# Differential attention: one mixed probability matrix per head, and the gate product between its steps

**Profile.** How to read it: one execution, slowest core, us unless ns; L and a number is a source line. 1 busy time by engine, 2 the same in 40 slices (tenths; PEclk the granted TensorE clock), 3 DMA queues, 4 the chain that set the end, 5 groups by cost and what they waited for, 6 DMA issues and landing times.

```text
span 1791.2 us, 22313 instructions
## 1 busy us (share of the span) xinstructions
PE 1666.0 (93%) x8724; PEld 1239.7 (69%) x8724; DVE 830.8 (46%) x1517; ACT 618.0 (35%) x1045; POOL 488.5 (27%) x284
## 2 busy tenths in 40 slices
PE   6999998999998999999899998899988998999897
PEld 6886886334336867896678886577866785688576
DVE  6675643121217547124563442654576615444454
ACT  3432452000113345132551233542233623533452
POOL 0330000000013350131801343322335243534624
PEclk9999999999999999999999999999999999899999
DMA  7763555999983220121211225512325031143522
GB/s 250 256 214 116 187 218 221 414 391 411 401 326 119 93 96 1 50 84 48 71 48 51 81 82 201 197 48 91 107 71 188 25 113 51 68 140 95 211 89 88
DMA packets 90657, 269.21 MB, mean 150 GB/s; under 512 B 5568, under 2 KB 9920, under 8 KB 83904
## 3 DMA queue, kind: packets, MB, share of 16 engines
q1 hardware_dynamic: 90560, 267.86, 41.0%
HBM read 266.80 MB, written 1.05 MB: 150 GB/s over the span
## 4 chain that ended last, share of the span: by engine, by line
PE 79%; DVE 10%; ACT 4%; issue 3%; POOL 2%; DMA 1%; POOLq 0%; SPq 0%; ACTq 0%; DVEq 0%
PE bank L390 11%; PE bank L392 11%; PE bank L391 11%; PE bank L774 6%; PE bank L502 6%; PE bank L928 5%; PE bank L477 3%; PE bank L794 3%; PE bank L749 2%; PE bank L1023 2%; PE bank L1025 2%; PE bank L1024 2%; PE bank L805 2%; PE bank L433 2%; PE bank L432 2%
## 5 line engine op out<-in xcount | busy, mean ns | idle before, releaser
L390 PE MATMUL bank<-split_ring,h_hi 128*128 128x512 f32 (+2 forms) x896 | 346.7, 387 | 12.3 <-DVE h_lo L1602 5.1
L392 PE MATMUL bank<-split_ring,h_lo 128*128 128x512 f32 (+2 forms) x896 | 343.0, 383 | 0.0
L391 PE MATMUL bank<-split_ring,h_hi 128*128 128x512 f32 (+2 forms) x896 | 342.9, 383 | 0.0
L2436 POOL TENSOR_TENSOR split_ring<-weights_qt_kt,split_ring 128x2048 fp32r<-128x2048 f32 (+2 forms) x34 | 145.8, 4290 | 457.6 <-ACT split_ring L1069 438.9
L1069 ACT ACTIVATE split_ring<-weights_qt_kt 128x2048 fp32r<-128x2048 f32 (+2 forms) x86 | 159.6, 1858 | 180.7 <-DMA weights_qt_kt<-in_w_in 97.1
L390 PEld LDWEIGHTS bank<-split_ring,h_hi 128*128 128x128 f32 x896 | 170.2, 190 | 45.6 <-issue 6.6
L392 PEld LDWEIGHTS bank<-split_ring,h_lo 128*128 128x128 f32 x896 | 170.0, 190 | 31.8
L391 PEld LDWEIGHTS bank<-split_ring,h_hi 128*128 128x128 f32 x896 | 170.4, 190 | 31.2 <-issue 0.5
L2403 POOL TENSOR_TENSOR small<-small 128x1 f32<-128x1 f32 (+3 forms) x53 | 55.3, 1044 | 341.9 <-DVE small L1567 161.1
L1069 ACT ACTIVATE head_rows<-bank 128x512 f32<-128x512 f32 (+2 forms) x95 | 48.9, 530 | 271.0 <-PE bank L392 85.0
L928 PE MATMUL bank<-v,probs 128*128 128x128 f32 x960 | 141.9, 289 | 0.0
(11 more groups left out here) (306 smaller groups left out, 2854.5 us busy)
## 6 DMA issues: line engine op xcount, KB each, us to landing
weights_qt_kt<-in_w_in SPq DMA_DIRECT2D x72, 1024.0 KB, 5.1
weights_qt_kt<-in_w_up_flat SPq DMA_DIRECT2D x16, 2048.0 KB, 11.8
weights_qt_kt<-in_w_down_flat SPq DMA_DIRECT2D x16, 2048.0 KB, 11.4
weights_qt_kt<-in_w_gate_flat SPq DMA_DIRECT2D x16, 2048.0 KB, 9.7
weights_qt_kt<-in_w_ada SPq DMA_DIRECT2D x12, 2048.0 KB, 8.1
weights_qt_kt<-in_w_br SPq DMA_DIRECT2D x12, 1024.0 KB, 7.5
weights_qt_kt<-in_w_kv SPq DMA_DIRECT2D x8, 1024.0 KB, 5.1
weights_qt_kt<-in_w_out SPq DMA_DIRECT2D x8, 1024.0 KB, 5.1
```

The source lines that it names most:

```text
L390: nc.tensor.matmul(out, h_hi, w_hi[:, c, :], start=(kt == 0), stop=False)
L391: nc.tensor.matmul(out, h_hi, w_lo[:, c, :], start=False, stop=False)
L392: mm = nc.tensor.matmul(out, h_lo, w_hi[:, c, :], start=False, stop=(kt == KT_D - 1))
L2436: g.tensor_tensor(k.split_ring[:, slot, 0:n], k.pool6[:, slot * SLOT:slot * SLOT + n], k.split_ring[:, slot, HALF:HALF + n].bitcast(F32), ...
```

**Old kernel.**

- time, median of 3 runs: 1789.83 us (1789.66 to 1793.69)
- profiled execution, its own time: 1793.15 us
- its span in the trace: 1791.2 us
- PE, PEld busy: 1666.0 (93%), 1239.7 (69%)
- DVE, ACT, POOL busy: 830.8 (46%), 618.0 (35%), 488.5 (27%)
- shares of the chain that ended last: PE 79%, DVE 10%, ACT 4%, issue 3%, POOL 2%

**Reference program.**

```python
def diff_attend(q, k, v, lam, scale):
    s = jnp.einsum('bqhmd,bkhmd->bhmqk', q, k).astype(jnp.float32) * scale
    p = jax.nn.softmax(s, axis=-1)
    a = (p[:, :, 0] - lam * p[:, :, 1]).astype(v.dtype)
    return jnp.einsum('bhqk,bkhv->bqhv', a, v)

def diff_finish(o, subln_g, lam_init):
    o = rms_norm_2(o, subln_g) * (1.0 - lam_init)
    return o.reshape(o.shape[:-2] + (DIFF_WIDTH,))
# in merge_branches:  ... + sigmoid(g_diff) * ((o_diff * silu(z_diff)) @ w_br_l[2])
```

**Modification.** Per query tile and head, both score products of the head's two halves go to two neighbouring banks (S0/S1 or G0/G1), one maximum is taken over both, two exps follow, and VectorE forms the first one plus (-lambda * sum1 / sum2) times the second. That one matrix is transposed, copied and multiplied by the values; the output step scales by 1/sum1. The gate product is cut into units of three matmuls, which stand between the steps of the attention (in layer 1 the first half of it stays ahead). The conditioning products stand at other steps. In layer 0 the query heads of tiles 2 and 3 are turned inside the loop. The low parts of the gate's weights are made by GpSimd, except the first in layer 1. The norm's gain is applied when the gated rows' transposes are read, no longer by GpSimd to the gate. Silu, the norm's powers and the gating of all tiles come after the last pair, and GpSimd waits for the gating before it splits one of the next weights.

```diff
@@ -152,11 +153,14 @@
             else:
                 for part, c0 in zip("kvq", (C_NAK, C_NAV, C_NAQ) if branch == "na" else (C_DK, C_DV, C_DQ)):
                     add_split((branch, l, part), c0, 512, branch, l, part, 3)
-                add_split(("z", l, b), C_Z + 512 * b, 512, "z", l, b, 3)
-            if branch == "diff":
-                if l + 1 < LAYERS:
+                if branch == "diff" and l + 1 < LAYERS:
                     add_conditioning(l + 1, range(4))
-                add_conditioning(l, range(4, 6))
+                    add_conditioning(l, range(4, 6))
+                src = cols(win, C_Z + 512 * b, 512)
+                after.append((("z", l, b, "s0"), src[:, 0:KT_S, :], ("first", "z", l, b)))
+                if branch == "diff" and l + 1 == LAYERS:
+                    add_conditioning(l, range(4, 6))
+                after.append((("z", l, b, "s1"), src[:, KT_S:KT_D, :], ("z", l, b, 3)))
             for half in range(2):
                 add_split(("gm", l, b, half), C_GM + 1024 * b + 512 * half, 512, "gm", l, b, half, 3)
...
@@ -196,7 +206,23 @@
 def conditioning_steps(l):
 
     todo = [(l + 1, n) for n in range(4)] if l + 1 < LAYERS else []
-    return {4 * i + 3: step for i, step in enumerate(todo + [(l, 4), (l, 5)])}
+    return dict(zip((0, 1, 2, 3, 5, 7) if todo else (-1, 1), todo + [(l, 4), (l, 5)]))
+
+
+GATE_UNITS = [{10: 6, 11: 5, 12: 5, 13: 6, 14: 5, 15: 5}, {3: 2, 4: 2, 5: 2, 6: 1, 7: 1}]
+
+
+def gate_unit(l, n):
+
+    pair, rest = divmod(n, 2 * KT_D)
+    part, rest = divmod(rest, KT_D)
+    tile, c = divmod(rest, KT_S)
+    return tiles_of(l, "q")[2 * pair + tile], part, c
+
+
+def head_pairs(l):
+
+    return [(t, h) for t in tiles_of(l, "q") for h in range(UNITS // 2)]
...
@@ -523,7 +552,11 @@
 
 
         wt = weights(("ada", l, n), KT_D, 512)
-        bank = k.bank_of["ada", l, n] = (split_bank if l == 0 and n < 4 else gemm_bank)(k.ada_rows_ready, l, n)
+        if l == 0 and n < 4:
+            bank = split_bank(k.ada_rows_ready, l, n)
+        else:
+            bank = use("O0" if (l, n) == (LAYERS - 1, 5) else "O1", k.ada_rows_ready, l, n)
+        k.bank_of["ada", l, n] = bank
         for c in range(2):
             for g in range(4):
...
@@ -943,11 +978,82 @@
                     turn(n)
                 if n >= 1:
                     values(n - 1)
-                if branch == "diff":
-                    if n in conditioning_steps(l):
-                        conditioning(*conditioning_steps(l)[n])
-                    if n - 1 in conditioning_steps(l) and conditioning_steps(l)[n - 1][0] > l:
-                        turn_conditioning(*conditioning_steps(l)[n - 1])
+
+        def paired_attention():
+
+            todo = head_pairs(l)
+
+            def scores(n):
+                t, h = todo[n]
+                keys = 512 if t >= 2 else TOK
+                if h == 0:
+                    wait(k.heads_turned, "diff", l, "q", t, 0)
+                banks = [use(bank, k.pair_mixed, l, t, h) for bank in PAIR_BANKS[n % 2]]
+                for j in range(2):
+                    rows = slice(64 * j, 64 * j + 64)
+                    mm = nc.tensor.matmul(banks[j][:, 0:keys], k.qt[rows, h, P * t:P * t + P], k.kt[rows, h, 0:keys],
+                                          start=True, stop=True)
+                mm.then_inc(k.scores_done.sem, k.scores_done.step("diff", l, t, h))
+
+            def turn(n):
+                t, h = todo[n]
+                wait(k.pair_mixed, l, t, h)
+                transposes(("p", "diff", l, t, h), [k.pair_probs[:, n % 2, P * c:P * c + P] for c in range(4 if t >= 2 else 2)],
+                           (k.probs_turned, "diff", l, t, h), bank="T0")
+
+            def values(n):
+                t, h = todo[n]
+                wait(k.probs_turned, "diff", l, t, h)
+                bank = k.bank_of["pv", "diff", l, t, h] = use("O0", k.pair_out, l, t, h)
+                last = 3 if t >= 2 else 1
+                for c in range(last + 1):
+                    mm = nc.tensor.matmul(bank[:, 0:P], k.pair_probs_t[:, n % 2, P * c:P * c + P], k.v[:, c, P * h:P * h + P],
+                                          start=(c == 0), stop=(c == last))
+                mm.then_inc(k.pv_done.sem, k.pv_done.step("diff", l, t, h))
+
+            def gate_units(first, count):
+
+                for unit in range(first, first + count):
+                    t, part, c = gate_unit(l, unit)
+                    kt = KT_S * part + c
+                    if kt == 0:
+                        k.bank_of["z", l, 2, t] = use("T1" if t % 2 == 0 else "O1", k.z_copied if t < 2 else k.z_read, l, 2, t)
+                    bank = k.bank_of["z", l, 2, t]
+                    w_hi, w_lo = split_weights(("z", l, 2, "s%d" % part), 512)
+                    h_hi, h_lo = (side[:, kt, P * t:P * t + P] for side in (k.h_hi, k.h_lo))
+                    nc.tensor.matmul(bank, h_hi, w_hi[:, c, :], start=(kt == 0), stop=False)
+                    nc.tensor.matmul(bank, h_hi, w_lo[:, c, :], start=False, stop=False)
+                    mm = nc.tensor.matmul(bank, h_lo, w_hi[:, c, :], start=False, stop=(kt == KT_D - 1))
+                    if (t, kt) == (3, KT_S - 1):
+                        mm.then_inc(k.gemm_done.sem, k.gemm_done.step("first", "z", l, 2))
+                    if kt == KT_D - 1:
+                        mm.then_inc(k.gemm_done.sem, k.gemm_done.step("z", l, 2, t))
+
+            units = 0
+            if l + 1 == LAYERS:
+                conditioning(*conditioning_steps(l)[-1])
+                gate_units(0, KT_D)
+                units = KT_D
+            for t in tiles_of(l, "q"):
+                if l + 1 == LAYERS or t < 2:
+                    turn_heads("diff", "q", t)
+            scores(0)
+            for n in range(len(todo) + 1):
+                if n + 1 < len(todo):
+                    scores(n + 1)
+                if n >= 1:
+                    values(n - 1)
+                if n in conditioning_steps(l):
+                    conditioning(*conditioning_steps(l)[n])
+                if l + 1 < LAYERS and n in (5, 6):
+                    turn_heads("diff", "q", n - 3)
+                if n in GATE_UNITS[l]:
+                    gate_units(units, GATE_UNITS[l][n])
+                    units += GATE_UNITS[l][n]
+                if n < len(todo):
+                    turn(n)
+                if n - 2 in conditioning_steps(l) and conditioning_steps(l)[n - 2][0] > l:
+                    turn_conditioning(*conditioning_steps(l)[n - 2])
 
         for b, branch in enumerate(BRANCHES):
...
@@ -1002,11 +1108,15 @@
                 for t in tiles_of(l, "kv"):
                     turn_heads(branch, "k", t)
                 project(branch, "q", "q")
-                gate_product()
-                for t in tiles_of(l, "q"):
-                    turn_heads(branch, "q", t)
-                wait(k.heads_turned, branch, l, "q", 3, 0)
-            attention(branch)
+                if branch == "na":
+                    gate_product()
+                    for t in tiles_of(l, "q"):
+                        turn_heads(branch, "q", t)
+                    wait(k.heads_turned, branch, l, "q", 3, 0)
+            if branch == "diff":
+                paired_attention()
+            else:
+                attention(branch)
 
             def turn_branch():
...
+                if n >= 2:
+                    wait(k.turned, "p", "diff", l, *pairs[n - 2])
+                for j in range(2):
+                    wait(k.max_ready, "diff", l, t, h, j)
+                    at = 2 * (n % 2) + j
+                    bank = k.banks[PAIR_BANKS[n % 2][j]][:, 0:keys]
+                    ins = activate(k.pair_probs[:, n % 2, 0:keys] if j == 0 else bank, bank, ACT.Exp,
+                                   bias=k.nmax[:, at:at + 1], scale=k.q_rstd[:, t, 2 * h + j:2 * h + j + 1],
+                                   accum_out=k.psums[:, at:at + 1])
+                ins.then_inc(k.pair_probs_ready.sem, k.pair_probs_ready.step(l, t, h))
+
+            def pair_turned(n):
+                t, h = pairs[n]
+                keys = 512 if t >= 2 else TOK
+                wait(k.turned, "p", "diff", l, t, h)
+                if n >= 2:
+                    wait(k.pv_done, "diff", l, *pairs[n - 2])
+                activate(k.pair_probs_t[:, n % 2, 0:keys], k.bank_of["p", "diff", l, t, h][:, 0:keys], ACT.Copy)\
+                    .then_inc(k.probs_turned.sem, k.probs_turned.step("diff", l, t, h))
+
             if branch == "diff":
+                wait(k.merged, l, b - 1, 1, 3)
+                for n in range(len(pairs) + 1):
+                    if n < len(pairs):
+                        pair_exp(n)
+                    if n >= 1:
+                        pair_turned(n - 1)
+                    if l + 1 < LAYERS and n in (5, 6):
+                        turn_heads("diff", "q", n - 3)
+                    if l + 1 < LAYERS and n in (8, 9):
```

(175 more changed lines are left out.)

26 lines of the change are left out of this document (18 added, 8 removed).

**After the run.** The kernel now needs 0.87% more time.

The changed kernel takes 1806.94 us (median of 4 runs, 1804.95 to 1809.01) against 1791.03 us for the kernel before beside it: the ratio is 1.0087, 95% interval 1.0075 to 1.0100, so it is slower by 15.6 us. The profiled execution of the changed kernel took 1804.95 us, with a span of 1802.9 us, 11.7 us more than the span before; its mean granted clock is 0.973 against 0.984.

The account below looks back on a forecast made before the run. TensorE was taken to bound the kernel, except in the two differential attention stretches. Gains of 18 us in layer 0 and 10 in layer 1, less 6 of waits, gave net 22: 1768 us, range 1754 to 1785.

Parts of the forecast that it names:

- Two steps of transposes and value products become one, 34 us less TensorE work: Differential attention, both layers: TensorE saves 1.66 us for each of 16 512-key pairs and 0.9 for each of 8 with 256.
- The new round is 4.6 us, no shorter than the old: Mix to mix, 512 keys: transposes 0.66, scores 1.06, maximum 1.2, small steps and output 0.9, mixing 0.8; 4.6 us a pair.
- Eight context pairs, of 256 keys each, at 4.4 us: Layer 0 attention: 8 pairs at 4.4 us with the conditioning products between them, part of about 85 us.
- The last eight pairs of layer 0 in 48.6 us: Layer 0 attention: two pairs at 4.8 us and six at 6.5 with five or six gate units each.
- Layer 1: eight pairs at 4.9, 39 us against 43: Layer 1 gate and attention, 11 + 43 us before: eight pairs at 4.9 take 39 us, 10 gained.
- Half the gate product ahead covers the preparation of the queries: Layer 1, ahead of the pairs: half the gate product stays there and covers query preparation, within the 10 us gained.
- Gating behind the last pair costs 3 us in each layer: Behind each layer's last pair: Silu, powers, gating, then GpSimd's split of gate weights; some 3 us of wait, 6 together.
- The strongest way to slower: VectorE needs 7 us per 512-key pair, 5.5 per 256; 167 us against 157, time 1800 us; chance of slower 0.06.

**Why the prediction was wrong.**

It forecast 1768 us (1754 to 1785), faster by 22; the kernel takes 1806.94, slower by 15.6, a ratio of 1.0087 (1.0075 to 1.0100). A slower outcome was given a chance of 0.06. The forecast was 18 us less for gate product and attention in layer 0, 10 less in layer 1, and 6 more for what now stands behind the last pairs. In the traces these are 4.1 less, 4.7 more (1.1 in preparing the queries, 3.6 in the pairs) and 12.7 more; all other stages are 1.6 shorter. The step that failed is the time of the pairs.

The main cause: mixing before the transposes lengthened a round that had no slack. Before, two units of 512 keys went round TensorE, VectorE and ScalarE in 4.42 us, with TensorE waiting 0.28 us of them. Now VectorE takes a maximum, an output and a mixing in turn, the banks of a pair are free only when it is mixed, and so each pair of 512 keys takes a serial round of 5.03 us. The second set of transposes and the second value product, which went, were not on that path; TensorE waited in their place and fell to half clock in part of the gaps. With the mixed pairs alone, and the gate product, Silu, gating and GpSimd's order put back, the kernel took 1816.16 us, 24 us more than before. Layer 1's attention was 8.7 us longer there, with TensorE waiting 12.4 us for the mixing; layer 0's was 9.8 longer, with 13.1 us of waits for the mixing and 9.9 for a bank that the turned conditioning rows share with the probabilities. How the loss divides between the round, the bank and the clock is not separated. What else the change moves, the gate product among it, gave 9 us of it back on balance. With VectorE's output step moved behind the mixing the steady round fell to 4.65 us in layer 1 and its attention from 47.6 to 45.1; the kernel took 7.3 us less.

Point by point:

- *Two steps of transposes and value products become one, 34 us less TensorE work.* The instructions went, 240 of them; PE busy fell by 8.6 us only, as others took longer, in part at half clock. In the steady round of the kernel before TensorE was nearly full (0.28 us of waiting in 4.42), so the work that went could bring a gain only if the round through the other engines became shorter too. With VectorE's mixings taken two by two, a second bank for the turned rows and GpSimd's early split together, the kernel took 1792.32 us, level with the one before: 10.1 us ahead of it where layer 0 turns y, which layer 1 gave back.
- *The new round is 4.6 us, no shorter than the old.* The mechanism was right, the size was 5.03: maximum 1.24, from there through the small steps and the output to the mixing 1.2, mixing 0.76, transposes 0.66, scores 1.08, and the issues between. The prediction had the round, and looked for its gain in the gate product that fills TensorE's idle 2 us: 33 us of matmuls no longer in front. All that was moved gave 9 us on balance.
- *Eight context pairs, of 256 keys each, at 4.4 us.* This is the step that failed most in layer 0: they took 47.6 us (1071.8 to 1119.4), 5.95 each, 12.4 us over the forecast, at a clock of 0.86. The 4.4 was worked out from no row. The transposes of conditioning rows and query heads share one bank with the probabilities; with a second bank these pairs took 43.4 us and the kernel was 6.3 us faster. In the chain of that run conditioning products, which now stand at nearly every pair, take another 11.0 us; no run moved them alone.
- *The last eight pairs of layer 0 in 48.6 us, six of them filled with five or six units of three gate matmuls.* 51.1 us (1119.4 to 1170.5); this term was close. With the gaps filled TensorE was busy 45.3 of the 51.1 us.
- *Layer 1: eight pairs at 4.9, 39 us against 43.* They took 47.6 against 44.0. The steady round is 5.03, but the first three are 7.2, 5.0 and 5.9 from transposes to transposes, with a conditioning product inside and scores of 2.03 us at half clock, and the sum left out filling and draining the ring.
- *Half the gate product ahead covers the preparation of the queries.* It does not: the first scores come 28.7 us after the k transposes, against 27.6, with 5.5 us less of the gate product ahead. In the trace VectorE subtracts the gate weights (1662.21, 2.29 us) before it takes the query squares that GpSimd's rotations wait for, as it did before the change (1662.79, 2.47 us); the gate product was not what set this stretch. This is read from the trace; no run tried it.
- *Gating behind the last pair costs 3 us in each layer.* The sign was right, the size was 7.5 in layer 0 and 5.2 in layer 1 (3.5 + 1.7). In layer 0 GpSimd stood idle for 18.01 us, then waited for the gating, and made its split beside VectorE in 4.01 + 6.44 us. With the split ahead of the gating the kernel was some 5 us faster.
- *The strongest way to slower named VectorE's turns as the cause and 1800 us as the time.* It had VectorE so busy that a pair of 512 keys takes 7 us. VectorE was busy 24.0 of the 47.6 us of layer 1's attention, and the steady round was 5.03 us: its order of steps counted, not its load. The rest of the way to a slower kernel was the shared bank, the half clock, the filling of the ring and the stretch behind the last pair.

On the clock, the trace shows the gate matmuls 0.43 us apart from 1189.99 to 1194.7, at a granted clock of 0.50 (1.2 GHz), after a stretch in which TensorE was busy 2.76 of 8.20 us, and 0.23 us apart once it is back at 2.4 GHz. The Trainium skill, page "TensorE: Matmul & The Clock Gate", section "What's actually happening", says that "the default state is throttled, and activity releases the throttle"; the trace agrees.

**What to carry to other kernels.**

In a pipeline over several engines, count the round first: which step frees the bank that the next scores need, and what stands between in each engine's program order. Work taken off an engine that waits in that round buys nothing, and may cost its clock; here the mixed pairs, with a bank shared in their round, cost 24 us, and what was put between their steps, or moved with them, gave 9 back. Let the engine that closes the round do first what the next engine waits for: one output step moved behind the mixing took 0.38 us out of a round of 5.03, and the kernel was 7.3 us shorter, though only 2.5 of them are seen in that layer's rounds.

**What the hardware showed.**

VectorE and GpSimd hold each other up when both read SBUF. In the changed kernel GpSimd's cast of 128x2048, begun 0.03 us after a subtraction of VectorE's, took 4.01 us, and the next cast 1.88; VectorE's first subtraction took 2.29 us, and the second, begun during the cast, 3.98. The times fit turns and not shared speed: 4.01 is about the 2.2 us until VectorE's second subtraction starts and 1.8 behind it, and 3.98 is about the 1.8 us to the end of the cast and 2.2 behind it. Tiny operations suffer most: an addition of 128x8 takes 1.80 us and a multiplication 4.42, where the same two take 0.17 us once GpSimd's split has ended. They end at 1191.00 and 1195.66, GpSimd's cast and subtraction at 1190.97 and 1195.63.

```profile
1178.58 2.29 DVE L2514 TENSOR_TENSOR y_hi<-weights_qt_kt,y_hi 128x2048 fp32r<-128x2048 f32 x1
1180.79 3.98 DVE L2514 TENSOR_TENSOR y_lo<-weights_qt_kt,y_lo 128x2048 fp32r<-128x2048 f32 x1
...
1189.20 1.80 DVE L1786 TENSOR_TENSOR small<-small,cols 128x8 f32<-128x8 f32 x1
1191.04 0.17 DVE L1787 TENSOR_SCALAR small<-small 128x8 f32<-128x8 f32 x1
1191.24 4.42 DVE L1788 TENSOR_TENSOR small<-small,cols 128x8 f32<-128x8 f32 x1
```

```profile
1178.61 4.01 POOL L2755 CAST split_ring<-weights_qt_kt 128x2048 fp32r<-128x2048 f32 x1 [5.44 <-DVE o L2484]
1182.70 6.44 POOL L2758 TENSOR_TENSOR split_ring<-weights_qt_kt,split_ring 128x2048 fp32r<-128x2048 f32 x1
1189.09 1.88 POOL L2755 CAST split_ring<-weights_qt_kt 128x2048 fp32r<-128x2048 f32 x1
1191.05 4.58 POOL L2758 TENSOR_TENSOR split_ring<-weights_qt_kt,split_ring 128x2048 fp32r<-128x2048 f32 x1
```

The operation with one tensor in, at 1191.04, passes in 0.17 us. The Trainium skill, page "GPSIMD Engine Reference", section "Specifications", has the SBUF interfaces shared with VectorE, with contention for instructions "with two SBUF inputs"; the trace agrees, down to operations of eight elements a partition.
